# A hybrid decoder step on one core: head norms, ropes, convolutions and one gate's projection moved under other work

## The diff under test

- **Under the projections.** From the sixth of the eight iterations on the loops are written out on PE, ACT and DVE. Before each half of a `project` PE runs at most one small step, named by its place (4 times the iteration plus the half): at place 21 the sums of squares of all 14 heads into 14 rows of one bank (`onecol` puts each head into its own row), at 24 to 30 two heads' scales each, spread over partitions by two matmuls, at 31 to 36 two heads' turned halves each, at 40 the turn of the compressed keys. DVE has the matching steps at the same places, between the steps of `compress` and, in the last three iterations, between convolutions. The reciprocal is now taken once of 14x264.
- `ada_bias` moves behind the `compress` of its iteration.
- **Convolutions** go to DVE during the last three projection iterations and a little after; ACT's silus stand between its evacuations of the projections.
- **Sample attention.** Slot 0 holds the selected keys of both sequences of a quarter, slot 1 their values, slot 2 the window's keys in one half and its values in the other, slot 3 a weight tile of z. Each page is fetched as two halves. Keys' slot is free after the scores. PE multiplies z's tile in parts of 6, 18, 4 and 4 matmuls at the quarter's four waits.

```diff
 # SP
+            def load_selected(s, use, q, dst):
+                sp.wait_ge(slot_used[s], use + 1)
+                for m in range(2):
+                    for p in range(PAGES):
+                        sp.dma_start(dst[:, m, p, :], I["cache_slc"][page_of(2 * q + m, p)].rearrange("a p n -> p (a n)")[:, 256 * s:256 * s + 256]
+                                     ).then_inc(cache_full[s], 16)
-            for s in range(SLOTS):
-                load(s, 15, I["w_in"][T_Z // 2 + s])
+            load(3, 15, I["w_in"][T_Z // 2])
...
             for q in range(4):
...
+                load_selected(0, 15 + q, q, slc_k)
+                if q == 0:
+                    sp.wait_ge(slot_used[2], 16)
+                else:
+                    sp.wait_ge(S["r_scores"], q)
+                load_window(q, 0, win_k, cache_full[2])
+                load_selected(1, 15 + q, q, slc_v)
+                sp.wait_ge(slot_used[2], 16 + q)
+                load_window(q, 1, win_v, cache_full[3])
+                if q < 3:
+                    load(3, 16 + q, I["w_in"][T_Z // 2 + q + 1])
 # PE
+            def head_sums():
+                pe.wait_ge(S["head_act"], 1)
+                for m in range(N_HEAD):
+                    mm = pe.matmul(bank[7][0:N_HEAD, 0:NT], cst("onecol")[:, 13 - m:13 - m + N_HEAD], hsq[:, m, :],
+                                   start=(m == 0), stop=(m == N_HEAD - 1))
+                mm.then_inc(S["head_pe"], 1)
+            def head_scales(n):
+                pe.wait_ge(S["head_dve"], n + 1)
+                for j in range(2):
+                    m = 2 * n + j
+                    mm = pe.matmul(bank[4 + 3 * j][:, 0:NT], ident[0:N_HEAD, m:m + 1].broadcast_to((N_HEAD, P)), hrow,
+                                   start=True, stop=True)
+                mm.then_inc(S["head_pe"], 1)
+            def head_turn(n):
+                pe.wait_ge(S["head_dve"], n + 8)
+                for j in range(2):
+                    mm = pe.matmul(bank[4 + 3 * j][:, 0:NT], cst("perm"), PR[:, ROPE_PAIRS[n] + j, :], start=True, stop=True)
+                mm.then_inc(S["head_pe"], 1)
+            def head_step(place):
+                if place == 5 * 4 + 1:
+                    head_sums()
+                if 6 * 4 <= place < 6 * 4 + 7:
+                    head_scales(place - 6 * 4)
+                if 7 * 4 + 3 <= place < 7 * 4 + 3 + 6:
+                    head_turn(place - 7 * 4 - 3)
+                if place == 10 * 4:
+                    compressed_turn()
...
+            def z_part(q, first, last):
+                for n in range(first, last):
+                    j, k = n // KT, n % KT
+                    mm = pe.matmul(bank[2 + j][:, 0:NT], slot_kt(3)[:, k, j * P:(j + 1) * P], hT[:, k, :], start=(k == 0), stop=(k == KT - 1))
+                    if k == KT - 1:
+                        mm.then_inc(slot_used[3] if j else S["proj_mm"], 1)
...
                 mm.then_inc(S["r_scores"], 1)
+                pe.wait_ge(slot_full[3], 16 * (16 + q - PAGED[3]))
+                pe.wait_ge(S["r_cmpmax"], q + 1)
+                z_part(q, 0, 6)
                 pe.wait_ge(S["r_imp"], q + 1)
                 pe.matmul(bank[4][:, 0:14], cst("gsum"), impb[:, 0, 0:14], start=True, stop=True).then_inc(S["r_impsum"], 1)
+                z_part(q, 6, 24)
                 pe.wait_ge(S["r_norm"], q + 1)
...
+                z_part(q, 24, 28)
                 pe.wait_ge(S["r_evac"], q + 1)
...
+                z_part(q, 28, 32)
                 pe.wait_ge(S["r_oevac"], q + 1)
 # ACT
+            def convolved(n):
+                tiles = slice(T_DNQ + 4 * n, T_DNQ + 4 * n + 4)
+                act.wait_ge(S["proj_evac"], T_DNQ + 4 * n + 8)
...
+                for b in range(4):
+                    act.wait_ge(S["conv_done"], 4 * n + b + 1)
+                    act.activation(PR[:, T_DNQ + 4 * n + b, 0:SEQ], convt[:, b, 0:SEQ], ACT.Silu).then_inc(S["conv_silu"], 1)
...
+            for i in range(3):
+                first_part(i + 8, lambda j: convolved(2 * i + j) if 2 * i + j < 5 else None)
                 ada_copy(3, i + 12)
...
+            convolved(5)
 # DVE
-            with dve.Fori(0, 8) as i:
-                ada_bias(i + 16, 2 * i + 32)
+            def cache_part(i, beside=lambda j: None):
                 dve.wait_ge(cache_full[3], 16 * PAGES * (i + 1))
...
+                        beside(3)
+                ada_bias(i + 16, 2 * i + 32)
+            def head_pair(n):
+                t0, w = HEAD_PAIRS[n]
+                dve.wait_ge(S["head_pe"], n + 2)
+                for j in range(2):
+                    ins = dve.scalar_tensor_tensor(PR[:, t0 + j, :], PR[:, t0 + j, :], par("hw")[:, w:w + 1], bank[4 + 3 * j][:, 0:NT],
+                                                   ALU.mult, ALU.mult)
+                ins.then_inc(S["head_dve"], 1)
...
+            with dve.Fori(0, 5) as i:
+                cache_part(i)
+            for i in range(5, 8):
+                cache_part(i, lambda j: head_step(4 * i + j))
+            for j in range(4):
+                convolve(2 * j)
+                convolve(2 * j + 1)
+                head_step(32 + j)
+            for m in (24, 25):
+                ada_bias(m, 2 * m)
+            head_step(36)
...
+            for t in range(8, 16):
+                convolve(t)
+            for m in (26, 27):
+                ada_bias(m, 2 * m)
...
+            for t in range(16, 20):
+                convolve(t)
+            for m in (28, 29):
+                ada_bias(m, 2 * m)
+            for t in range(20, DNT):
+                convolve(t)
```

More of the change, by code:

```diff
@@ L59 @@
 SLOT = KT * 256
-PAGED = (3, 3, 3, 11)
+PAGED = (4, 4, 4, 8)
 N_ADA0 = 2 * D // 256
@@ L354, in _ @@
             for q in range(4):
[L355 to L362, removed]
+                load_selected(0, 15 + q, q, slc_k)
[9 more added lines that the diff above has]
+                    load(3, 16 + q, I["w_in"][T_Z // 2 + q + 1])
+            sp.wait_ge(S["head_dve"], 14)
             sp.dma_start(O["kv"], PR[:, T_KC:T_DNQ, :]).then_inc(S["stored"], 16)
@@ L545, in ada_reduce, with project @@
                 mm.then_inc(S["ada_reduced"], 1)
-            def project(s, use, t, b, paged=0):
+            def project(s, use, t, b, paged=0, beside=lambda j: None):
                 pe.wait_ge(slot_full[s], 16 * (use + 1 - paged))
@@ L578, in _ @@
+            with pe.Fori(0, 5) as i:
+                first_part(i, lambda j: None)
                 ada_reduce(1, i + 16)
[L579 to L582, removed]
+            for i in range(5, 8):
+                first_part(i, lambda j: head_step(4 * i + j))
+                ada_reduce(1, i + 16)
+            for i in range(3):
+                first_part(i + 8, lambda j: head_step(4 * i + 32 + j))
+                if i == 2:
+                    pe.wait_ge(S["cmp_done"], 1)
@@ L596, in _ @@
             pe.wait_ge(S["ada_done"], N_ADA1 + 1)
[L597 to L615, removed]
             pe.wait_ge(S["cmp_done"], 1)
-            for s in range(SLOTS):
-                project(s, 15, T_Z + 2 * s, 2 * s, 8 if s == 3 else 0)
-            pe.wait_ge(S["proj_evac"], T_END + 4)
+            pe.wait_ge(S["proj_evac"], T_Z + 4)
             for m, t in enumerate((T_VS, T_VS + 1, T_VW, T_VW + 1)):
@@ L694, in _ @@
                     pe.wait_ge(S["r_out"], q)
[L695 to L699, removed]
+                    pe.wait_ge(S["proj_evac"], T_Z + 2 * q + 4)
+                pe.wait_ge(cache_full[0], 16 * 2 * PAGES * (q + 1))
+                pe.wait_ge(cache_full[2], 16 * (q + 1))
                 for j in range(4):
@@ new lines, in _, with head_root @@
+            with act.Fori(0, 5) as i:
+                first_part(i)
+            act.wait_ge(S["proj_evac"], T_DNQ + 4)
+            for n, (t0, count) in enumerate(HEAD_GROUPS):
+                m = 0 if n == 0 else 6 + 2 * n
+                ins = act.activation(hsq[:, m:m + count, :], PR[:, t0:t0 + count, :], ACT.Square)
+            ins.then_inc(S["head_act"], 1)
+            def head_root(j):
+                if j == 0:
+                    act.wait_ge(S["head_pe"], 1)
+                    act.activation(hrow, bank[7][0:N_HEAD, 0:NT], ACT.Sqrt, bias=epst[0:N_HEAD, :],
+                                   scale=1.0 / P).then_inc(S["head_act"], 1)
```

211 lines of the change are left out of this document (112 added, 99 removed).

## The computation

```
h  = RMSNorm(x) * (1 + scale1) + shift1                  # scale, shift, gate: c @ w_ada + b_ada
[q | kc vc ks vs kw vw | nsa gates | dn q,k,v | a | b | z | merge] = h @ w_in
q, kc, ks, kw = RMSNorm per head;   q, ks, kw = rope     # 8 + 2 + 2 + 2 heads of 128
x += gate1 * W_out( sigmoid(G_nsa) * (NSA(h) @ w_br_a) + sigmoid(G_dn) * (GatedDeltaNet(h) @ w_br_b) )
x += gate2 * PEER( RMSNorm(x) * (1 + scale2) + shift2 )
```

## The kernel as it stood

| | us |
|---|---|
| median of three runs | 3313.51 |
| profiled execution, device time | 3319.12 |
| its span on the core | 3317.3 |
| PE busy | 2925.8 (88%) |
| DVE busy | 1695.2 (51%) |
| ACT busy | 965.3 (29%) |
| mean granted PE clock | 0.926 of full speed |

### One profiled run, no edit

One profiled execution on the slowest core, in us unless ns is written; L12 is line 12 of the kernel. 1 busy time (PEld: TensorE's weight loads), 2 busy tenths in 40 slices (PEclk: granted clock), 3 DMA queues, 4 the chain that ended last, 5 costly groups with the idle time before them and its releaser, 6 DMA issues.

```text
span 3317.3 us, 42568 instructions
## 1 busy us (share of the span) xinstructions
PE 2925.8 (88%) x16456; PEld 2463.2 (74%) x16456; DVE 1695.2 (51%) x2731; ACT 965.3 (29%) x1257; POOL 18.6 (1%) x21
## 2 busy tenths in 40 slices
PE   5799895684467879989889999999999999999999
PEld 2577773563256848879888888888887888888887
DVE  0154425551253150046535987777674666666665
ACT  1000001241121111123331135554443444444443
POOL 0000000000000000000000000000000000000000
PEclk8899997796678779989999999999999999999999
DMA  9565676113312036665433445566697788887885
GB/s 399 219 228 208 231 292 208 56 47 102 147 76 83 32 149 256 253 278 194 164 129 145 172 171 222 217 229 221 263 391 288 253 293 284 295 288 283 291 284 184
DMA packets 182494, 707.03 MB, mean 213 GB/s; under 512 B 20854, under 2 KB 119798, under 8 KB 144758
## 3 DMA queue, kind: packets, MB, share of 16 engines
q1 hardware_dynamic: 170726, 671.94, 54.7%
q10 hardware_dynamic: 9360, 16.85, 1.3%
q0 software_dynamic: 2304, 16.78, 1.3%
HBM read 662.81 MB, written 51.09 MB: 215 GB/s over the span
## 4 chain that ended last, share of the span: by engine, by line
PE 79%; DVE 10%; DMA 6%; SPq 2%; issue 2%; ACT 2%; DVEq 0%; ACTq 0%
PE psum L554 13%; PE psum L1039 12%; PE psum L1088 7%; PE psum L1090 7%; PE psum L1089 7%; PE psum L1040 6%; PE psum L998 5%; PE psum L914 3%; PE psum L915 3%; PE psum L916 3%; DMA ring<-in_w_ada 3%; PE psum L534 2%; PE psum L1019 2%; DMA ring<-in_w_in 1%; DVE xT L1572 1%
## 5 line engine op out<-in xcount | busy, mean ns | idle before, releaser
L554 PE MATMUL psum<-hT,ring 128*128 128x264 f32 x2560 | 602.4, 398 | 70.5 <-DMA ring<-in_w_in 33.6
L1995 DVE TENSOR_TENSOR w_lo<-ring,w_hi 128x1024 fp32r<-128x1024 f32 x464 | 545.0, 1219 | 196.5 <-ACT w_hi L1449 196.5
L554 PEld LDWEIGHTS psum<-hT,ring 128*128 128x128 f32 x2560 | 499.2, 196 | 168.8 <-issue 69.1
L1039 PE MATMUL psum<-h_both,w_hi 128*128 128x512 f32 x1664 | 593.1, 399 | 1.2 <-DVE h_both L2011 1.2
L1040 PE MATMUL psum<-h_both,w_lo 128*128 128x256 f32 x1664 | 466.0, 280 | 0.0
L1449 ACT ACTIVATE w_hi<-ring 128x1024 fp32r<-128x1024 f32 x464 | 451.9, 1045 | 32.8 <-ACT CK L1436 25.6
L1088 PE MATMUL psum<-w_hi,acts 128*128 128x512 f32 x1024 | 398.6, 389 | 0.5 <-DVE acts L2047 0.5
L1090 PE MATMUL psum<-w_hi,acts 128*128 128x512 f32 x1024 | 398.4, 389 | 0.0
L1089 PE MATMUL psum<-w_lo,acts 128*128 128x512 f32 x1024 | 398.4, 389 | 0.0
L1039 PEld LDWEIGHTS psum<-h_both,w_hi 128*128 128x128 f32 x1664 | 312.7, 188 | 79.4 <-issue 7.9
L1040 PEld LDWEIGHTS psum<-h_both,w_lo 128*128 128x128 f32 x1664 | 313.1, 188 | 0.0
(11 more groups left out here) (413 smaller groups left out, 3584.5 us busy)
## 6 DMA issues: line engine op xcount, KB each, us to landing
ring<-in_w_peer_u SPq DMA_DIRECT2D x64, 2048.0 KB, 8.7
ring<-in_w_peer_v SPq DMA_DIRECT2D x64, 2048.0 KB, 7.9
ring<-in_w_ada SPq DMA_DIRECT2D x48, 2048.0 KB, 12.2
ring<-in_w_in SPq DMA_DIRECT2D x42, 2048.0 KB, 8.0
arena<-gelu_scratch SPq DMA_DIRECT2D x64, 512.0 KB, 8.6
arena<-route_w SPq DMA_DIRECT2D x64, 512.0 KB, 9.4
ring<-in_cache_cmp SPq DMA_DIRECT2D x64, 256.0 KB, 3.4
ring<-in_cache_slc SPq DMA_DIRECT2D x64, 256.0 KB, 3.0
```

What stands on the lines that cost most here:

```text
L554: mm = pe.matmul(bank[b + j][:, 0:NT], w[:, k, j * P:(j + 1) * P], hT[:, k, :], start=(k == 0), stop=(k == KT - 1))
L1039: pe.matmul(out, top[:, k, c], h2_both[:, :, k, 0:SEQ], start=k == 0, stop=False)
L1995: dve.tensor_tensor(w_lo[:, s, cols], ring[:, s, cols], w_hi[:, s % 2, cols], ALU.subtract).then_inc(S["expert_lo"], 1)
```

## Measured

Run time went down by 2.5%.

The changed kernel takes 3233.11 us, the median of four runs (3219.97 to 3235.88); the kernel before took 3312.71 on the same chip (four runs). The ratio is 0.9748, with a 95% interval from 0.9725 to 0.977. The forecast was 3217 in a range from 3170 to 3264. The profiled execution took 3230.49 us with a span of 3227.9 us and a mean granted clock of 0.941 (0.926 before).

A forecast was written before the change was run, and what follows sets the result against it. The prediction saw PE bounding the projections, DVE the norms and z's convolutions, and an engine chain sample attention. Terms -132.3 and +35.9 make -96.4 us: 3319.1 becomes 3222.7 profiled, forecast 3217 as median, range 3170 to 3264.

The forecast's parts named there:

- Stalls of weight tiles: First eight projection iterations: with the bias behind the compression, PE's waits for weight tiles go, -36.6 us.
- Two waits of PE for DVE: Iterations seven and eight, at `head_scales`: PE idles 10.6 us each, plus 2.5 at low clock; 27 us in all.
- Last three iterations: Last three projection iterations: DVE's convolutions and ropes fit beside PE; +4.5, +1.8 and -1.9 us, ending at 532.5.
- the handovers that were costed at nothing: Eleven PE-DVE handovers in the projections, taken without wait; the rival had 5 us each, +55, 3272 us, chance 0.08.
- Before the first unit: Between projections and first attention unit: 15.9 us stay of 156.5, so the unit starts at 548.4, -132.3 us.
- The unit stage "as it is": Attention units ahead of sample attention: left unchanged, with the output copies and gate loads on SP costed at nothing.
- Waits between quarters: Sample attention: PE's three waits for the window's keys grow to 22.5 us each from 12, plus 2.5 low clock.
- price by bytes and price by count: Sixteen half pages between quarters: 8 us by bytes, 15.9 by count (taken); the bytes rival gave 3193 us, chance 0.14.
- z at 3.3 us a quarter: Sample attention: z's matmuls at full clock cost 2.7 + 1.8 less 1.2 us a quarter, within a 36.6 us quarter.
- The sum: Whole kernel: -132.3 before the units and +35.9 in sample attention make -96.4 us; 3222.7 profiled, 3217 forecast.
- stalls did not stay: Rival, projections: pages and weight tile issued together land later, so weight stalls remain; +36.6 us, 3254 us, chance 0.14.
- The slower case: Rival, between quarters: keys wait behind z's load; from 55 us a wait, 3.4 a page, above 3314 us, chance 0.04.

The follow-up runs named there:

- The earlier steps: The changed kernel with DVE's small steps in iterations six to eight put one place earlier, ahead of the compression's step: 3210.12 us, ratio 0.9688.
- short convolutions: The changed kernel with the last three taps of the first twenty convolution tiles done on 16 columns instead of 256: 3228.12 us, ratio 0.9748.
- each order alone: Two runs on the changed kernel: only DVE's small steps one place earlier (3210.12 us); only SP's next-quarter keys loaded ahead of z's tile (3165.11 us).
- fixed page numbers: The changed kernel with selected keys' and values' half pages fetched at page numbers written into the program, not read from the table: 3209.99 us, ratio 0.9689.
- both orders: The changed kernel with DVE's small steps one place earlier and SP's next-quarter keys loaded ahead of z's tile: 3129.09 us, ratio 0.9448.
- both orders and hardly any z: The changed kernel with DVE's steps earlier, keys ahead of z's tile, and z's 32 matmuls a quarter cut to two: 3138.19 us, ratio 0.9466.
- keys ahead alone: The changed kernel with SP loading the next quarter's keys and window keys before z's next weight tile: 3165.11 us, ratio 0.9554.

## Review

### Why the prediction was right, and where its sizes were off

The sign, the range and the mechanism hold. By its steps:

- **Stalls of weight tiles: right, and shown alone.** DVE's cycle was computed as 31.9 us and is 31.9. The bias moved alone gives 33 us; the term was 36.6. The prediction misread as five waits and 33.6 us in the projections, where there are four and 29.3; the term was taken from the iteration's length and does not rest on it.
- **Two waits of PE for DVE: right in place, 4.5 us short in size.** They were 12.54 and 11.70 us instead of twice 10.6, and behind each of them `head_scales` lost 1.0 us and the half of a `project` 2.65 at the lower clock (10.04 against 7.39). That is 31.5 us where the term had 27. The earlier steps take most of it away, so it is indeed the order on DVE.
- **Last three iterations: right.** 109.2 us against 109.0 predicted, no wait at any of the handovers that were costed at nothing; the short convolutions show that they have room.
- **Before the first unit: 13.5 us instead of 15.9.** With the two points above it starts at 550.65 (predicted 548.4).
- **The unit stage "as it is": 5.1 us too little.** It took 61.2 us (550.7 to 611.9) where it took 56.1, at a granted clock of 0.81 instead of 0.91, and PE's busy time grew by as much (53.99 against 48.72). It took 61.1 to 61.3 us at 0.80 or 0.81 in the profiles of four more kernels (each order alone, fixed page numbers, short convolutions). With both orders the same stage, behind the same wait of 10.0 us, took 54.3 at 0.94, and 59.2 at 0.84 with both orders and hardly any z. So the time goes with the granted clock; what decides that clock stays open. The two ends, with the columns of the earlier trace rows:

```profile
550.70:611.90 61.20, 53.99 (x288) 43.66 (x289) 39.33 (x192) 35.45 (x145) 0.00 (x0) 0.81 0.58 184
525.60:579.90 54.30, 46.92 (x288) 37.97 (x289) 39.38 (x192) 35.41 (x145) 0.00 (x0) 0.94 0.61 192
```

- **Waits between quarters: right in mechanism, 1.7 us each too small.** 23.63, 24.07 and 24.91 against 22.5. The choice between price by bytes and price by count was the term that mattered: sixteen half pages took 16.7 us, 1.05 each, where a whole page took 0.99, so count it is. In the first of them 0.8 us more is the issue (16.7 against 15.9) and 0.7 the stretch from the quarter's end to the first key page (1.4 against 0.7); the landing was 0.3 shorter. The reading of a number costs as much for half a page as for a whole one, and leaving it out saved 0.53 us a half page. The Trainium skill, "DMA: Bandwidth & Descriptors", section "Latency and other measured facts", gives about 600 ns as the floor of a register load (`tensor_load`). The load's own rows are less than half of that, in this kernel as in the kernel before, so here the measurement decides (ns, minimum, median and maximum):

```profile
L313 SPq TENSOR_LOAD <-ptab x192: 262/268/527, 101.5 to 809.1; - x192
```

- **z at 3.3 us a quarter: wrong in its working, harmless in the sum by luck.** The first part took 4.5 us in three quarters and not 2.7: full clock was assumed there, and that is the sign that the prediction named (nearly twice the price). The turn was wrong the other way: the sum, which calls itself one at full clock, took its 3.0 us from a row at the lower clock, and it took 1.64. The two nearly cancel: a quarter was put at 36.6 us, 39.1 behind a wait, and measured 36.2 (first), 38.5 (second) and 39.7 (third). What z costs in all is less than its own time: taken out of the kernel with both orders, it shortens the stage by 2.9 us.
- **The sum.** Sample attention ends at 839.9; 827.6 was predicted. The 12.3 us are 4.5 at the end of the eight iterations (428.0 against 423.5), 0.2 in the last three, -2.4 before the first unit, 5.1 in the units and 4.9 in sample attention (228.0 against 223.1). The 5.4 us of the untouched rest go the other way, and the time around the span is 0.8 longer (2.6 against 1.8), so the profiled execution is 7.8 over its forecast (3230.5 against 3222.7). The median is 16 over since the profiled execution of before lay 5.6 over its median and that of after lies 2.6 under.

The rivals: stalls did not stay, half pages did not go by bytes, and the handovers that were costed at nothing did not wait. The slower case had its mechanism right (the queue between quarters costs 72.6 us, which the change need not have paid) and its price wrong: it would have taken 55 us a wait, which is 3.0 us a page by the prediction's own terms and not 3.4, since issue and landing of the window are in the 55.

### What to carry to other kernels

Before a transfer is put into an in-order queue, look at what it waits for: a load whose buffer comes free last, put first, held back everything behind it and cost 72.6 us here. An engine's small step for another engine belongs ahead of that engine's own long wait, not behind it. And work that fills PE's waits can cost far less than its own time: here 46.7 us of it lengthened the stage by 2.9, for without it the transposes behind a wait took 3.04 us instead of 1.64. So judge such fill by removing it, and look for the next chain (here the gates' way through memory) before shortening a wait.

### What the runs showed of the hardware

- A DMA of a page whose number is read from a table takes SP 1.05 us for half a page and 0.99 for a whole one; with the number written in the program a half page takes 0.52. In that kernel a half page lands after 6.0 us in the median instead of 2.2, with twice the rate of issue and other pages.
- Behind one and the same wait PE comes back at either speed, and what decides it was not settled. The row of z's first part in the first quarter stands behind a wait of 2.68 us in every kernel with the whole of z. It is 2.91 us long in the kernel after and with both orders, and 4.59 with the keys ahead alone, whose PE program is that of the kernel after:

```profile
624.05 4.59 PE L738 MATMUL psum<-hT,ring 128*128 128x264 f32 x12 [2.68 <-DVE smS L1835]
```

- In the later quarters this row is 4.2 to 4.6 us long in all kernels with the whole of z, with a wait of 24 us ten us earlier (after) and without one (both orders). The granted clock of sample attention was 0.71 before the change, 0.81 after it, 0.96 with both orders, and 0.79 with both orders and hardly any z.
